# A transformer block in fp32 on one core: output product by tokens with the weights moving, norms of three token blocks beside it, and a first query block fed from chunks of h2

**Profile.** The page is one execution under the profiler, slowest core; times in us unless marked ns, Lnnn a source line. Parts: engine busy times, 40 slices in busy tenths (PEclk is TensorE's granted clock), DMA queues, the critical chain, the costliest instruction groups (busy, mean ns, idle before and its releaser), DMA issues.

```text
span 4576.0 us, 56500 instructions
## 1 busy us (share of the span) xinstructions
PE 4189.7 (92%) x21035; PEld 3621.8 (79%) x21035; DVE 2875.8 (63%) x3286; ACT 1397.1 (31%) x1621; POOL 1262.2 (28%) x643
## 2 busy tenths in 40 slices
PE   7899999999879979598999999799997999999996
PEld 2588887888758868387998999799896888888885
DVE  0333766656536633555799876567765777777776
ACT  0322332444421122222222676222222222222221
POOL 0001333000002300123555444577771122212110
PEclk9799999999999989699999999899998999999998
DMA  8324776000016662375555568999995888888883
GB/s 288 114 67 146 209 213 185 33 32 32 28 51 185 191 147 82 92 167 142 139 175 177 140 178 218 327 347 345 339 349 213 321 331 319 319 319 307 318 304 129
DMA packets 698212, 917.53 MB, mean 201 GB/s; under 512 B 135467, under 2 KB 533859, under 8 KB 661987
## 3 DMA queue, kind: packets, MB, share of 16 engines
q1 hardware_dynamic: 620147, 562.95, 40.5%
q0 software_dynamic: 40928, 285.23, 17.0%
q10 hardware_dynamic: 37008, 67.65, 4.9%
HBM read 846.51 MB, written 69.22 MB: 200 GB/s over the span
## 4 chain that ended last, share of the span: by engine, by line
PE 69%; DMA 10%; DVE 10%; issue 5%; ACT 3%; SPq 1%; POOL 1%; ACTq 0%; DVEq 0%; POOLq 0%
PE ps L120 21%; PE ps L121 20%; PE ps L122 20%; DMA pu<-in_peer_u_dram 7%; PE ps L1977 2%; DVE pT L1689 2%; PE ps L2394 2%; DMA wm<-in_w_mod_dram 1%; DVE ring L1817 1%; PE ps L2139 1%; DMA ring<-in_peer_u_dram,sidx 1%; DVE ring_e L1701 1%; SPq L595 0%; POOL pTul L750 0%; DMA mod_scratch<-modT 0%
## 5 line engine op out<-in xcount | busy, mean ns | idle before, releaser
L750 POOL TENSOR_TENSOR pTul<-pT,pTuh 128x1024 fp32r<-128x1024 f32 x256 | 646.6, 2526 | 509.6 <-ACT pTuh L1127 507.9
L120 PE MATMUL ps<-h2h,pTuh 128*128 128x384 f32 x2048 | 707.5, 345 | 81.8 <-POOL pTul L750 80.8
L121 PE MATMUL ps<-h2l,pTuh 128*128 128x384 f32 x2048 | 695.2, 339 | 0.0
L122 PE MATMUL ps<-h2h,pTul 128*128 128x384 f32 x2048 | 695.1, 339 | 0.0
L120 PE MATMUL ps<-vDh,coh 128*128 128x512 f32 x1536 | 602.4, 392 | 28.9 <-DVE col L1500 28.8
L121 PE MATMUL ps<-vDl,coh 128*128 128x512 f32 x1536 | 601.6, 392 | 0.0
L122 PE MATMUL ps<-vDh,col 128*128 128x512 f32 x1536 | 601.0, 391 | 0.0
L726 POOL TENSOR_TENSOR mbuf<-mbuf,silu 128x2048 f32<-128x2048 f32 x64 | 255.3, 3989 | 924.5 <-DMA mbuf<-in_w_mod_dram 923.8
L1127 ACT ACTIVATE pTuh<-pT 128x1024 fp32r<-128x1024 f32 x256 | 271.1, 1059 | 771.4 <-DVE pT L1689 758.3
L1689 DVE STREAM_TRANSPOSE pT<-pu 128x1024 f32<-128x1024 f32 x256 | 316.1, 1239 | 244.8 <-DMA pu<-in_peer_u_dram 190.9
L120 PEld LDWEIGHTS ps<-h2h,pTuh 128*128 128x128 f32 x2048 | 393.2, 192 | 92.2 <-POOL pTul L750 74.8
(11 more groups left out here) (340 smaller groups left out, 7805.7 us busy)
## 6 DMA issues: line engine op xcount, KB each, us to landing
vraw<-in_peer_v_dram SPq DMA_DIRECT2D x128, 1024.0 KB, 7.0
mbuf<-in_w_mod_dram SPq DMA_DIRECT2D x64, 1024.0 KB, 6.1
pu<-in_peer_u_dram ACTq DMA_DIRECT2D x256, 256.0 KB, 6.2
pu<-in_peer_u_dram SPq DMA_DIRECT2D x256, 256.0 KB, 5.6
wraw<-in_w_in_dram SPq DMA_DIRECT2D x48, 1024.0 KB, 8.4
wm<-in_w_mod_dram SPq DMA_DIRECT2D x16, 2048.0 KB, 8.7
gelu_scratch<-act_g SPq DMA_DIRECT2D x128, 192.0 KB, 3.7
route_scratch<-route SPq DMA_DIRECT2D x24, 1024.0 KB, 6.0
```

The costliest lines, as they stand in the source:

```text
L120: pe.matmul(out, lh, rh, start=first, stop=False)
L121: pe.matmul(out, lh, rl, start=False, stop=False)
L122: return pe.matmul(out, ll, rh, start=False, stop=last)
L750: pool.tensor_tensor(pTul[s][:, c, :], pT[s][:, c, :], pTuh[s][:, c, :].bitcast(fp32), ALU.subtract).then_inc(u_lo, 1)
```

**Timings so far.**

- median of 3 runs: 4578.18 us (4562.21 to 4580.85)
- profiled execution, its own time: 4577.72 us
- span of the profile: 4576.0 us
- TensorE busy (matmul): 4189.7 us, 92%
- VectorE busy: 2875.8 us, 63%
- ScalarE busy: 1397.1 us, 31%
- GpSimd busy: 1262.2 us, 28%
- chain that ended last: PE 69%, DMA 10%, DVE 10%, issue 5%, ACT 3%

**Task.**

```python
# token mixing
y_a = attend(q, k, v).reshape(B, S, H * 128) @ w_o_mla     # 256 context keys + 512 latent keys
y_b = fourier_mix(f) @ w_fourier                           # real 2-D DFT in 4 channel groups of 256
merged = sigmoid(ga) * y_a + sigmoid(gb) * y_b
y_x = merged @ w_out                                       # the output product
x = layer_norm(ALPHA * x + g1 * y_x, ln1_g, ln1_b)
# channel mixing (PEER): product-key retrieval over 128 x 128 experts
h2 = layer_norm(x) * (1 + sc2) + sh2
q = (h2 @ peer_wq).reshape(T, 8, 2, 128)                   # query blocks, then scores against keys,
...                                                        # top-k, expert products, last norm
```

**Patch.** Six things are changed together.

1. Output product: the merged tokens are the stationary operand and w_out moves, in 16 units of 512 input x 512 output channels with four buffers. The result is tokens x channels, so nothing is turned back; VectorE multiplies it by a row of g1, adds the residual, and takes the norm's statistics. The first three quarters of the output channels are made for all token blocks together; the last quarter is made token block by token block.
2. Norms: each token block's norm follows its part of the last quarter, so those of three blocks lie beside the product. The second norm's normalising of these three is done by ScalarE, with a shift that GpSimd makes.
3. The modulation of h2 is spread over channels by copies on chip, in place of a store and gathering loads; it alternates between ScalarE and VectorE. The first query block takes each chunk of h2 as it comes. The query weights are loaded earlier.
4. Attention: the low halves of the next pair's weights move from VectorE to GpSimd, and the order of scores, turnings, values and next-pair projections is changed.
5. Fourier: group 0 is begun inside the last head pair; the turning for the next group is put ahead of a group's second product.
6. The merge's first weights and operands are split among the last Fourier group's work.

The diff, cut to its core ("..." marks what is left out):

```diff
 # loads
-            sp.wait_ge(w_lo, NM - 1)
-            sp.dma_start(wraw[1][:, :, :], wout_v[:, :, 0:P]).then_inc(w_in_[1], 16)
+            def out_unit(u):
+                g, k = u // 4, u % 4
+                sp.dma_start(oraw[k][:, :, :], wout_v[:, 4 * k:4 * k + 4, 512 * g:512 * g + 512]).then_inc(o_in[k], 16)
             sp.wait_ge(w_lo, NM)
+            out_unit(0)
+            sp.wait_ge(w_used, NM - 1)
+            out_unit(1)
             sp.wait_ge(w_used, NM)
+            out_unit(2)
+            sp.wait_ge(m_lo, DC)
+            out_unit(3)
...
-            for w, at in enumerate((M_SH2, M_SC2)):
-                sp.dma_start(mod_d[w].rearrange("(c p) -> p c", p=P), modT[:, at:at + DC, 0],
-                             allow_slow_non_contiguous=True).then_inc(mod_kept, 16)
...
-            for k in range(4):
-                for w in range(2):
-                    sp.dma_start(mod2[32 * k:32 * k + 32, w, :],
-                                 mod_d[w, QD * k:QD * k + QD].rearrange("(c r) -> r c", r=32),
-                                 allow_slow_non_contiguous=True).then_inc(mod_in, 16)
+            for u in range(5, UNITS):
+                sp.wait_ge(w_used, NM + u - 3)
+                out_unit(u)
+            for b in range(TB - 1):
+                x1_store(b)
+            sp.wait_ge(w_used, NO)
+            query_unit(0, 1)
+            query_unit(P, 0)
+            x1_store(TB - 1)
 # GpSimd: low halves of the next pair's weights
+            with pool.Fori(1, HEADS // 2) as p:
+                pool.wait_ge(pw_hi, 2 * p + 1)
+                for src, c0, c1 in q_parts:
+                    ins = pool.tensor_tensor(pql[:, :, c0:c1]..., src, pqh[:, :, c0:c1]..., ALU.subtract)
+                ins.then_inc(pw_lo, 1)
+                pool.wait_ge(pw_hi, 2 * p + 2)
+                pool.tensor_tensor(pkl[:, :, :], praw_kv[:, :, :], pkh[:, :, :].bitcast(fp32),
+                                   ALU.subtract).then_inc(pw_lo, 1)
 # TensorE: attention pair, from the seventh scores on
                 scores(6)
+                scores(7)
                 values(0)
                 turn(4)
-                scores(7)
+                if not last:
+                    rope_part(p + 1)
                 turn(5)
+                pe.wait_ge(exp_done, 8 * p + 7)
                 if not last:
-                    pe.wait_ge(o_set, 2 * p + 1)
-                    rope_part(p + 1)
+                    query_part(p + 1, 0)
+                else:
+                    f_turn(0)
                 turn(6)
                 if not last:
-                    pe.wait_ge(exp_done, 8 * p + 7)
-                    query_part(p + 1, 0)
+                    query_part(p + 1, 1)
+                else:
+                    pe.wait_ge(exp_done, 8 * p + 8)
+                    g_part(0, 0)
                 turn(7)
+                if last:
+                    g_part(0, 1)
                 if not last:
-                    query_part(p + 1, 1)
                     swap_part(p + 1)
+                    pe.wait_ge(o_set, 2 * p + 1)
+                    key_part(p + 1, 0)
                 values(1)
 # TensorE: Fourier
-            fourier_group(0)
-            with pe.Fori(1, FG) as g:
-                fourier_group(g)
+            g_part(0, 2)
+            g_part(0, 3)
+            f_turn(1)
+            y_part(0)
+            for g in range(1, FG):
                 for n in range(4):
+                    g_part(g, n)
+                if g < FG - 1:
+                    f_turn(g + 1)
+                y_part(g)
 # TensorE: output product
-            def out_block(n, s, first=False):
...
-            def out_turn(n, y):
...
+            def out_product(g, b, k, c):
+                bank, t = pb[4 * (g % 2) + b], slice(P * b, P * b + P)
+                return mm3(pe, bank[:, :], mh[:, c, t], ml[:, c, t], ohi[k][:, c % 4, :], olo[k][:, c % 4, :],
+                           c == 0, c == DC - 1)
+            pe.wait_ge(w_out_, NM)
+            pe.wait_ge(mu_set, 2)
+            for g in range(3):
+                if g == 2:
+                    pe.wait_ge(w_out_, NM + 4)
+                for k in range(4):
+                    pe.wait_ge(w_lo, NM + 4 * g + k + 1)
+                    for c in range(4 * k, 4 * k + 4):
+                        if g == 0:
+                            pe.wait_ge(m_lo, c + 1)
+                        for b in range(TB):
+                            mm = out_product(g, b, k, c)
+                            if c == DC - 1 and b < TB - 1:
+                                mm.then_inc(y_tile, 1)
+                    mm.then_inc(w_used, 1)
+            for b in range(TB):
+                pe.wait_ge(w_out_, NM + 5 + b)
+                for k in range(4):
+                    pe.wait_ge(w_lo, NM + 12 + k + 1)
+                    for c in range(4 * k, 4 * k + 4):
+                        mm = out_product(3, b, k, c)
...
+            def tokens_first(c):
+                if c >= 4:
+                    pe.wait_ge((h2_affine, h2_affine_odd)[c % 2], (c - 4) // 2 + 1)
                 for b in range(TB):
+                    mm = pe.transpose(pb[4 + c % 4][:, P * b:P * b + P], xn2[:, c, b, :], ident[:, :])
+                mm.then_inc(h2_turned, 1)
...
+            def q_block(n, s, first=False):
                 pe.wait_ge(w_lo, n + NO + 1)
                 pe.wait_ge(w_out_, n + NO - 1)
                 for c in range(DC):
+                    if first:
+                        pe.wait_ge(h2_split, c + 1)
                     mm = mm3(pe, pb[s][:, :], w2h[s][:, c, :], w2l[s][:, c, :], h2h[:, c, :], h2l[:, c, :], c == 0,
                              c == DC - 1)
+                    if first and c + 4 < DC:
+                        tokens_first(c + 4)
 # VectorE: residual by tokens, norms
+            def residual(g, b):
...
+                dve.tensor_tensor(ytmp[n % 2][:, :], pb[4 * (g % 2) + b][:, :], g1row[:, cols], ALU.mult).then_inc(w_out_, 1)
+                dve.wait_ge(w_out_, NM + n + 1)
+                dve.scalar_tensor_tensor(out=xres[:, b, cols], in0=xres[:, b, cols], scalar=ALPHA, in1=ytmp[n % 2][:, :],
+                                         op0=ALU.mult, op1=ALU.add).then_inc(y_added, 1)
+                dve.wait_ge(y_added, n + 1)
+                return dve.bn_stats(stats1[:, b, g, :], xres[:, b, cols])
...
+            for b in range(TB):
+                norm1(b)
+                if b == TB - 1:
+                    spread(b - 1)
+                norm1_out(b)
+                if b != TB - 2:
+                    spread(b)
```

More of the change, by code:

```diff
@@ L555, in _, with x1_store @@
+            def x1_store(b):
                 sp.wait_ge(x1_set, b + 1)
                 sp.dma_start(x1_d[P * b:P * b + P, :], xres[:, b, :]).then_inc(x1_stored, 16)
[L558 to L562, removed]
+            for b in range(TB - 1):
+                x1_store(b)
@@ L563, in _ @@
+            sp.wait_ge(w_used, NO)
+            query_unit(0, 1)
+            query_unit(P, 0)
+            x1_store(TB - 1)
+            sp.dma_start(keys[:, :, :], a["peer_keys"][0].rearrange("h p k d -> k (h p) d")).then_inc(par_in, 16)
+            mod_unit(48, 3, 47)
             sp.wait_ge(keys_turned, 4)
-            with sp.Fori(0, DC // 2) as i:
+            mod_unit(49, 4, 48)
+            with sp.Fori(1, DC // 2) as i:
                 for s in (1, 0):
                     sp.wait_ge(w_lo, 2 * i + NO - s)
-                    for k in range(4):
-                        sp.dma_start(w2raw[s][32 * k:32 * k + 32, :, :],
-                                     wq_v[k][:, :, bass.ds(i * (2 * P) + (1 - s) * P, P)]).then_inc(w_in_[s], 16)
+                    query_unit(i * (2 * P) + (1 - s) * P, s)
@@ L917, in tile_hi, with f_high, g_high, y_high @@
                 act.activation(dst, src, ACT.Copy).then_inc(pj_hi, 1)
-            def queries(p, after0=None, after1=None):
-                tile_hi(p, 0, qrh[:, :], pb[4][:, :])
+            def f_high(g):
+                for cb in range(2):
+                    act.wait_ge(f_turned, 2 * g + cb + 1)
+                    act.activation(fh[:, :, P * cb:P * cb + P], pb[cb][:, :].rearrange("p (b c) -> p b c", b=TB),
+                                   ACT.Copy).then_inc(f_hi, 1)
+            def g_high(g, n):
+                act.wait_ge(g_done, 4 * g + n + 1)
+                act.activation(gh[:, n % 2, n // 2, :], pb[2 + n][:, :], ACT.Copy).then_inc(g_hi, 1)
+            def y_high(g):
+                for k in range(2):
+                    act.wait_ge(y_done, 2 * g + k + 1)
+                    act.activation(yh[:, 2 * g + k, :], pb[6 + k][:, :], ACT.Copy).then_inc(y_hi, 1)
+            def queries(p, after0=None, after1=None, after2=None):
+                tile_hi(p, 0, qrh[:, :], pb[5][:, :])
                 if after0:
@@ L949, in keep_out, with weigh @@
                                    ACT.Copy).then_inc(o_set, 1)
[L951 to L956, removed]
+                def weigh(n):
```

(163 more changed lines are left out.)

450 lines of the change are left out of this document (181 added, 269 removed).

**After the run.** The kernel now needs 2.3% less time.

The kernel after the change takes 4474.55 us (median) against 4574.97 us before it in the same measurement: a ratio of 0.9765, 95% interval 0.9745 to 0.9784, so 100 us or 2.35% faster. The profiled execution took 4475.08 us, its span is 4473.4 us. One of the four executions, in the slow state, took 10378.3 us: it counts in the median and not in the ratio, and the median of the other three is 4474.01 us.

A forecast was written before the change was run, and what follows sets the result against it. TensorE was taken to bound the kernel where the change acts, apart from pauses waiting for producers. Gains of 27 + 10 + 45 + 30 + 15 less 5 us made 122 us; forecast 4455 us, range 4420 to 4505.

The forecast's parts named there:

- Norms and first query block: Behind the output product: norms of three blocks beside its last quarter, first query block between the chunks; together about 45 us.
- a pause of 22 us: Before the normalised tokens are turned: the last block's whole norm chain stays behind the product, leaving 22 us of 41.2.
- 13 us of VectorE per block against 11 us of product: Last quarter of the output product: norming a block takes VectorE about 13 us, its product some 11 us.
- Start of the output product: First w_out units get own buffers and load during the merge: about 22 us less waiting for the first weights' low half.
- 5 us of clock: Start of the output product: some 5 us of low clock behind the pause goes too.
- 9.6 us of turnings gone: Output product: turning the product back, 9.6 us, goes; the sum counts 10.
- new cost: Last quarter of the output product: the fourth weight unit loads only when its buffer falls free, 5 us lost.
- Attention and Fourier: Fewer waits for low halves: about 30 us with the clock for Fourier, 15 us for attention.
- the step that gave the gain in attention to GpSimd: Attention: the pair weights' low halves move to GpSimd, about 15 us less.

**Why the prediction was right, and which of its steps were not.**

The kernel became 100 us faster (4574.97 to 4474.55 us), within the forecast range of 4420 to 4505 us and 20 us above the forecast of 4455 us. The main cause is that TensorE waits less for its producers from attention to the first query block: from the first scores to the last of the query blocks it was idle for 150 us before and 64 us after, and busy for 19.0 us less, of which 9.6 were the turnings of the product. By the starts of its matmuls, attention, Fourier and the entry to the merge gave 54.0 us, the way into the output product and the product itself 34.1 us, the norms with the first query block 43.2 us: 131 us. The merge, which was not to change, gave 26.7 us back.

- Norms and first query block, forecast 45 us, measured 43.2. This step held, and its reason was tested. With the last quarter made for all blocks together, so that norms start only at the end of the product, the pause before the normalised tokens was 43.4 us instead of 15.3 and the kernel took 4504.04 us. The forecast left a pause of 22 us, from 13 us of VectorE per block against 11 us of product. The blocks came 11.0 us apart on VectorE (the first norm's first passes of three blocks start at 1759.77, 1770.76 and 1781.74 us), and it then waited 1.78 us for the last block's product, so it kept pace and the pause was shorter. With the first query block put back behind all chunks, the way from product to last query block was 10.4 us longer.
- Start of the output product, forecast 22 us and 5 us of clock, with 9.6 us of turnings gone and 5 us of new cost: about 32 us, measured 34.1. The size held by luck, for the reason was wrong. The forecast read the wait of 22.2 us as one for the first weights, which buffers of their own and earlier loads would end. It was the wait for the third block's weights, whose load stood in the transfer queue behind a store of the modulation vectors (two small transfers, 15.7 us to landing) and eight loads that gathered them back (7.9 us of issue): it was issued 55.7 us after the load of the second block's weights, and VectorE stood idle for 33 us ahead of that low half. The kernel before with only these moved behind the weight loads took 4554.24 us instead of 4577.51 in the same measurement, the wait was gone, and the product took 182.2 us instead of 206.9, 24.7 us less: 2.5 us beside the wait, where the forecast had 5 of clock. The change takes both out of the queue, by copies on VectorE, and its product takes 176.6 us; the other 5.6 us are what is left for the turnings and the rest. Whether the buffers and earlier loads alone would have ended the wait as well was not tried.
- The new cost of 5 us for the fourth weight unit of the last quarter was oversized: TensorE waited 1.3 us for those low halves in the whole product.
- Attention and Fourier, forecast 15 and 30 us, measured 46.7 together up to the last Fourier product: by the start of the last scores, whose place in the order changed too, about 19 and 27. At the entry to the merge came 7.3 us more, for which the sum had no term; a wait of 7.2 us for the low half of attention's output had stood there. The waits in question fell as forecast (for probabilities 23.6 to 4.6 us, for Fourier's low halves 11.8 to none). But the step that gave the gain in attention to GpSimd, which takes VectorE's subtractions, failed. With these back on VectorE the kernel took 4452.44 us against 4449.28 (both with GpSimd held back in the merge, as told below), which the measurement hardly separates; by the traces GpSimd's share is about 5 us. The rest stays with VectorE doing it all, so by elimination it is left to the order of scores, turnings and projections, which no run tested. Putting Fourier's first group back behind the last head pair made the expert stages start 8.9 us later (4461.94 us for the kernel, against the same 4449.28). What of the 54 us each other moved step gives was not taken apart.
- The missing step is the merge. The sum had no term for a stage that keeps its instructions and only gets other neighbours in time. Before, VectorE's low half of each 2048-wide weight started, from the fourth of the 16 blocks on, 0.4 to 0.8 us ahead of GpSimd's product of the modulation weights, which then took 5.07 us instead of 3.63 on average, and a short sum off the path took longer in turn. After, GpSimd's product came 0.4 to 1.2 us ahead in 14 blocks, and the low half, which is on the path, took 4.72 us instead of 2.29, with a block every 18 us instead of every 16.6. With one wait that lets GpSimd begin only after the low half, the kernel took 4449.28 us, 25 us less, and the merge was back at 265.8 us (262.7 before the change, 289.4 with it).

So the forecast came near because misses offset each other. Against its 122 us, attention, Fourier and the entry to the merge gave 9 us more, the output product 2 us more, the norms 2 us less, the merge cost 26.7 us and the stages behind 2 us: 102.6 us, the difference of the two spans.

The Trainium skill states a rule for this on the page "SBUF — State Buffer", section "Who interferes with whom": a VectorE instruction with two inputs from SBUF contends with a GpSimd instruction that reads SBUF, and the order of issue decides which of the two is blocked. The traces agree in both orders: the blocked low half ended 2.15 us after GpSimd did, about its length alone, and GpSimd's product grew from 3.63 to 5.07 us when it came second. VectorE's sum `mred` (one input, 3.81 us at 1847.55) and a gated product (one input from PSUM, 0.69 us at 1469.50 in the kernel before) kept their times beside a running GpSimd product. The collision also stands once in the part that was changed: two low halves of h2 that began 0.2 us behind GpSimd's product, at 1810.59, took 4.56 us instead of 1.47, and TensorE waited 1.1 us for them.

**What to carry to other kernels.**

A wait named in the trace is only the last link. Before its size goes into a sum, follow the producer back to the transfer and read the queue's timeline, because a small store and a gather ahead of a large load can be the whole pause, and here moving them alone gained 23 us. After a change, look at the stages that were not touched, by mean time per shape before and after: an unchanged instruction that has doubled (here 2.29 to 4.72 us) may be in a collision, which one added wait can test. Where two engines collide and one of them is off the path, order them with a semaphore instead of leaving the order to when a transfer happens to land.

**What the runs showed of the hardware.**

The order in which VectorE and GpSimd collide, once taken, repeated in these profiles: before the change 13 merge blocks in a row have VectorE first, at 16.6 us a block, after it 14 in a row have GpSimd first, at about 18 us, although the loops that the two engines run there are the same but for the entry. What sets the order at the entry was not tested.

Executions of one kernel spread. The change alone gave 4452.02, 4474.01 and 4475.08 us; with GpSimd held back in the merge until the low half is done, four executions lay between 4449.05 and 4450.10 us. That the one of 4452.02 us had VectorE first is possible and not shown, since only one execution was profiled. It cannot be the only source: with the first query block behind the chunks, an execution of 4478.42 us has the collision in its profile, and two others took 4495.43 and 4496.97 us. Another may be the first expert stage, which no edit touches: from its first to its last product it took between 1293.8 and 1307.7 us in the profiles of the eight kernels.
